# The lead-in of a hybrid attention and convolution layer: six column tiles per arriving row tile, modulation sums on TensorE, gate sums on VectorE

## The chip, the cores and the metric

The kernel runs on one core of a Trainium2 chip, as one program. The metric is the device time in microseconds (us) of one execution; lower is better. Three runs of the kernel before gave 544.35, 545.06 and 544.94 us, median 544.94. The engines are PE (TensorE), DVE (VectorE), ACT (ScalarE), POOL (GpSimd) and SP (SyncE, which here issues all DMAs).

## What is computed

One decoder layer over 1024 tokens with model width 1024, all in float32.

```python
shift, scale, gate = split(silu(c) @ w_ada + b_ada, 3)       # w_ada 1024 x 3072
h = rms_norm(x, norm_w) * (1 + scale) + shift                # 1024 tokens x 1024
q, k, v, gate_a, u, gate_b = split(h @ w_in)                 # 512,128,128,512,1024,512 columns
q, k = rope(rms_norm(q)), rope(rms_norm(k))                  # 8 query heads, 2 key heads, 64 wide
y_a = sliding_window_sink_attention(q, k, v, sinks) * silu(gate_a)   # window 128
a, g = split(u); z = a * sigmoid(g)                          # 512 channels each
z = silu(layer_norm(causal_depthwise_conv(z, width=31)))
y_b = z * silu(gate_b)
out = x + gate * (concat(y_a, y_b) @ w_out)
```

## The kernel before

Each product with a weight matrix is made of three matmuls on values split in a high and a low part (`three`, L529 to L533): ACT copies a weight piece to the high part (`w_hi`, L840 to L848), POOL subtracts it from the loaded piece for the low part (`w_lo`, L364 to L369). The activations `h` are split in the same way: ACT writes `h32` and its high part (`modulate`, L850), DVE subtracts (`split_h`, L1141).

The order on each engine is written out by hand, with semaphores between engines. The work falls into stages.

1. The lead-in. `x` arrives as eight tiles of 128 tokens; ACT sums squares (`sum_x`), POOL makes the reciprocal roots, DVE scales the rows, PE transposes them (`x_transposes`) into one of two banks of `tr`. The modulation needs, for each of eight groups `k` of 128 model channels, two columns of `silu(c) @ w_ada`: DVE adds up seven row tiles of a slab (`ada_sums`) and PE the eighth and the sum over partitions (`ada_cols`). Then ACT modulates the 512 tokens of the first half. As soon as `h` of group `k` is split, PE adds its share to four column tiles (each 128 channels by 512 tokens, 24 matmuls over eight groups), L548 to L561. After that come tiles 4 to 15, one after the other (L573 to L613), the second half of `x` being transposed inside tile 5. These 16 tiles are `a` and `g` of the convolution, for both halves of the tokens.
2. The gate sum. `silu(c)` times the last 1024 columns of `w_ada`: ACT scales eight pieces (`gate_product`), POOL adds seven of them up (L378 to L385).
3. The convolution. DVE turns a finished pair of tiles to `z` (`glu`, L1169) and runs 31 taps for each of four channel tiles, 124 instructions over 128x1024 (`taps`, L1179 to L1199). They are handed out in `tap_steps`: 68 steps, the first 6 and the last 6 of one tap, the others of two. `taps(n)` stands at fixed places of DVE's order.
4. The token stage, a loop over 128-token blocks: PE makes q, k, v, then a chain over DVE (`sum_squares`, L1228), POOL (`rms_qk`, `rope`), PE and ACT runs the attention, with taps between.
5. The gate columns, layer norm, and the output product, in PE's order from L757 on; `gdiag` (L1334) and the last taps stand in DVE's order there, and PE waits for them in `gate_row` and `ln_mean`.

SP issues the loads in the order in which they stand in its program; three buffers `raw` take the pieces of weights, and a load waits until the piece three before it has been used.

## Time and profile before

| | |
|---|---|
| device time, median of 3 runs | 544.94 us (544.35 to 545.06) |
| profiled execution, first to last instruction | 540.8 us, mean granted TensorE clock 0.943 |
| PE busy | 451.1 us (83%) in 2025 matmuls |
| DVE busy | 364.1 us (67%) in 395 instructions |
| POOL busy | 298.0 us (55%) in 214 |
| ACT busy | 191.0 us (35%) in 440 |

The profiled execution's own time is given by its span, 540.8 us; the median of the runs lies 4.1 us above it, which is what surrounds the first and the last instruction. Busy shares are means over all stages. Which engine sets the pace of a stage is read from the chain of waits and from the timelines of a stretch, where each row has its start in us from the span's start, the time to the end of the merged piece, the engine, the source line, what is written and read, and in brackets how long the engine sat idle before it and what released it.

### The profile page before, as it was taken

The page shows a single profiled execution, that of the slowest core. Times are in us where ns is not written, and L with a number is a line of the kernel's source. Part 1 is how long each engine was busy: PE and PEld are TensorE (multiplying, and loading weights), DVE is VectorE, ACT ScalarE, POOL GpSimd, SP SyncE. Part 2 cuts the span into 40 slices and gives each one's busy share as a digit, 9 for nine tenths or more (in the row PEclk, how much of TensorE's full clock was granted, in tenths as well). Part 3 has the DMA queues.
Part 4 walks back from the last instruction along what each step waited for, and adds up shares of the span by engine and source line. Part 5 has one row for each costly group of instructions (what it writes and reads, how often), then busy time and mean ns, then how long its engine had stood idle before and what let it go on. Part 6 is the DMA issues. An engine that isn't in the chain of part 4 may idle for free.

```text
span 540.8 us, 5555 instructions
## 1 busy us (share of the span) xinstructions
PE 451.1 (83%) x2025; PEld 340.1 (63%) x2025; DVE 364.1 (67%) x395; ACT 191.0 (35%) x440; POOL 298.0 (55%) x214
## 2 busy tenths in 40 slices
PE   0378899989598085689799699999889997899996
PEld 0267787868487074555565456675666775678885
DVE  0688733799999586888978987754977239913111
ACT  4233648422010014454645646841215224330000
POOL 1431102699160886888998998444403093496122
PEclk9998999999799687699999899999989999799999
DMA  7999400554100000000120202321112012234111
GB/s 244 292 275 323 159 2 6 189 155 122 44 0 6 1 5 6 5 2 5 55 67 1 58 22 49 70 79 39 37 41 78 1 57 98 79 116 157 58 40 58
DMA packets 46375, 41.94 MB, mean 78 GB/s; under 512 B 10425, under 2 KB 41197, under 8 KB 46348
## 3 DMA queue, kind: packets, MB, share of 16 engines
q1 hardware_dynamic: 46348, 41.59, 25.7%
q8 instruction: 16, 0.26, 0.2%
q14 instruction: 11, 0.09, 0.0%
HBM read 37.38 MB, written 4.19 MB: 77 GB/s over the span
## 4 chain that ended last, share of the span: by engine, by line
DVE 28%; POOL 27%; PE 27%; issue 11%; ACT 2%; SPq 2%; DMA 2%; POOLq 0%; ACTq 0%; DVEq 0%
DVE cacc L1195 12%; POOL rot L424 6%; PE pm L531 6%; PE pm L533 5%; PE pm L532 5%; POOL rsq L407 4%; POOL rot L421 4%; POOL xr L491 3%; DVE z L1195 2%; POOL wts L367 2%; POOL rot L426 2%; DMA slab<-in_w_ada 2%; DVE ada_acc L1126 2%; PE pv L672 2%; POOL h L473 1%
## 5 line engine op out<-in xcount | busy, mean ns | idle before, releaser
L367 POOL TENSOR_TENSOR wts<-raw,wts 128x1024 fp32r<-128x1024 f32 x30 | 82.2, 2756 | 93.6 <-ACT wts L847 93.6
L531 PE MATMUL pm<-h,wts 128*128 128x512 f32 x224 | 95.0, 424 | 14.4 <-DVE z L1174 5.4
L1195 DVE SCALAR_TENSOR_TENSOR cacc<-z,cw,cacc 128x1024 f32<-128x1024 f32 x60 | 101.8, 1743 | 0.2
L533 PE MATMUL pm<-h,wts 128*128 128x512 f32 x224 | 90.2, 403 | 0.0
L532 PE MATMUL pm<-h,wts 128*128 128x512 f32 x224 | 90.2, 403 | 0.0
L1195 DVE SCALAR_TENSOR_TENSOR z<-z,cw 128x1024 f32<-128x1024 f32 x60 | 85.8, 1466 | 0.1
L531 PEld LDWEIGHTS pm<-h,wts 128*128 128x128 f32 x224 | 43.9, 196 | 33.8 <-issue 8.3
L713 PE MATMUL pm<-wts,h 128*128 128x256 f32 (+1 forms) x128 | 49.0, 383 | 1.5 <-DVE z L1174 1.5
L533 PEld LDWEIGHTS pm<-h,wts 128*128 128x128 f32 x224 | 43.7, 195 | 9.8
L532 PEld LDWEIGHTS pm<-h,wts 128*128 128x128 f32 x224 | 44.1, 197 | 9.0 <-issue 0.8
L847 ACT ACTIVATE wts<-raw 128x1024 fp32r<-128x1024 f32 x30 | 30.7, 1054 | 49.5 <-PE pm L533 26.9
L714 PE MATMUL pm<-wts,h 128*128 128x256 f32 (+1 forms) x128 | 45.4, 355 | 0.0
L715 PE MATMUL pm<-wts,h 128*128 128x256 f32 (+1 forms) x128 | 45.4, 355 | 0.0
L491 POOL TENSOR_TENSOR xr<-xr,obuf 128x512 f32<-128x512 f32 x16 | 20.4, 1289 | 33.2 <-DVE obuf L1369 33.2
L713 PEld LDWEIGHTS pm<-wts,h 128*128 128x128 f32 x128 | 26.2, 204 | 15.0 <-issue 11.0
L424 POOL TENSOR_TENSOR rot<-qk,tab 128x256 f32<-128x256 f32 (+1 forms) x32 | 35.2, 1118 | 0.0
L385 POOL TENSOR_TENSOR gacc<-gacc,raw 128x1024 f32<-128x1024 f32 x7 | 19.2, 2745 | 26.1 <-ACT raw L906 25.5
L860 ACT ACTIVATE h<-tr,modB,modA 128x512 f32<-128x512 f32 (+1 forms) x32 | 22.5, 798 | 30.0 <-issue 19.6
L1369 DVE TENSOR_TENSOR obuf<-pm,gbc 128x512 f32<-128x512 f32 x9 | 6.2, 691 | 37.4 <-PE pm L787 24.7
L650 PE MATMUL ps<-kT,qT 64*128 64x256 f32 (+1 forms) x128 | 18.8, 415 | 12.9 <-DVE sel L1241 12.9
L785 PE MATMUL pm<-wts,h 128*128 128x512 f32 x72 | 28.6, 397 | 0.1
L787 PE MATMUL pm<-wts,h 128*128 128x512 f32 x72 | 28.0, 389 | 0.0
(179 smaller groups left out, 924.6 us busy)
## 6 DMA issues: line engine op xcount, KB each, us to landing
raw<-in_w_in SPq DMA_DIRECT2D x18, 512.0 KB, 4.8
slab<-in_w_ada SPq DMA_DIRECT2D x16, 512.0 KB, 7.5
xs<-in_x SPq DMA_DIRECT2D x8, 512.0 KB, 6.5
raw<-in_w_ada SPq DMA_DIRECT2D x8, 512.0 KB, 3.7
xr<-in_x SPq DMA_DIRECT2D x8, 512.0 KB, 3.4
out<-xr SPq DMA_DIRECT2D x16, 256.0 KB, 2.0
raw<-in_w_in SPq DMA_DIRECT2D x16, 128.0 KB, 2.7
raw<-in_w_out SPq DMA_DIRECT2D x8, 256.0 KB, 3.8
```

Of the source, the lines that this page charges most:

```text
L367: gp.tensor_tensor(wts[:, slot, 1, ks, :], raw[:, raw_at["w", i] % 3, :].rearrange("p (k n) -> p k n", k=4), wts[:, slot, 0, ks, :].bitcas ...
L424: last = gp.tensor_tensor(r2[:, :, :, lo:lo + 32], src[:, :, :, other:other + 32], si, ALU.mult)
L491: gp.tensor_tensor(xr[:, t, sl], xr[:, t, sl], obuf[:, i % 2, :], ALU.add).then_inc(g_fin, 1)
L531: pe.matmul(out, hi_w, hi_x, start=first, stop=False)
L532: pe.matmul(out, lo_w, hi_x, start=False, stop=False)
L533: return pe.matmul(out, hi_w, lo_x, start=False, stop=last)
L713: pe.matmul(o, x_hi, w_hi, start=(k == 0), stop=False)
L714: pe.matmul(o, x_hi, w_lo, start=False, stop=False)
L715: last = pe.matmul(o, x_lo, w_hi, start=False, stop=(k == KT - 1))
L785: pe.matmul(o, h[:, 0, k, ts], w[0], start=(k == 0), stop=False)
L847: act.activation(wts[:, slot, 0, ks, :], raw[:, r % 3, :].rearrange("p (k n) -> p k n", k=4), ACT.Copy).then_inc(a_hi, 1)
L1195: ins = dve.scalar_tensor_tensor(out=acc, in0=src, scalar=cw[:, i, j:j + 1], in1=acc, op0=ALU.mult, op1=ALU.add)
```

## The change

The weights of the first six column tiles come row tile by row tile (`early_hi`, `early_lo`: 768 columns of one group `k`), so that six tiles grow in the loop over `k` in place of four. The sums for the modulation go from DVE to PE: `ada_rows` multiplies `silu(c)`, spread to 32 columns, with the slab, four row tiles in four groups of 32 output partitions, for two groups `k` at a time (four times 512 columns in all, the first split in two calls of 256); ACT copies the rows out (`ada_copy`), and `ada_cols` adds four of them up with the vector `quad`. The slabs of the later three pairs are loaded 256 columns wide. `x` is loaded first; its second half is transposed from `k` = 4 on in the same loop, through one bank of `tr`, since the other holds a column tile. The ten remaining tiles come in pairs of `g` and `a`. The gate sum goes from ACT and POOL to eight instructions of DVE, ahead of the first tap. Before the token stage DVE now has 17 steps of taps where it had 19.

```diff
-        units = [(w_in, A0), (w_in, G0), (w_in, G0 + U), (w_in, A0 + U), (w_in, Q0), (w_in, Q0 + U), (w_in, K0),
-                 (w_in, GB0), (w_in, GB0 + U), (w_in, GA0), (w_in, GA0 + U),
-                 (w_out, U), (w_out, 0), (w_out, 2 * U), (w_out, 3 * U)]
-        slots = [1, 2, 3, 1, 2, 3, 1, 2, 3, 1, 2, 3, 1, 0, 2]
...
-        used = [10, 9, 12, 16, 31, 31, 32, 36, 40, 44, 48]
-
-        free = [0, 0, 0, used[0], used[1], used[2], used[3], used[4], used[5], used[6], used[7],
-                used[8], used[9], 0, used[10]]
-
-        pieces = [(0, 0), (1, 0), (0, 1), (1, 1)] + [(u, p) for u in range(2, len(units)) for p in range(2)]
-
-        raws = [("w", i) for i in range(6)] + [("g", i) for i in range(KT)] + [("w", i) for i in range(6, len(pieces))]
+        units = [(w_in, A0 + EARLY * P), (w_in, K0), (w_in, Q0), (w_in, Q0 + U), (w_in, GB0), (w_in, GB0 + U),
+                 (w_in, GA0), (w_in, GA0 + U), (w_out, U), (w_out, 0), (w_out, 2 * U), (w_out, 3 * U)]
+        slots = [0, 1, 2, 3, 2, 3, 1, 2, 3, 1, 0, 2]
+
+        free = [0, 10, 12, 14, 31, 31, 32, 36, 40, 44, 0, 48]
+
+        pieces = [(u, p) for u in range(len(units)) for p in range(2)]
+
+        raws = [("e", k) for k in range(KT)] + [("w", 0), ("w", 1)] + [("g", i) for i in range(KT)]
+        raws += [("w", i) for i in range(2, len(pieces))]
...
+        x_order = [(0, k) for k in range(4)]
+        for k in range(4, KT):
+            x_order += [(0, k), (1, k - 4)]
+        x_order += [(1, k) for k in range(4, KT)]
...
+            for t in range(4):
+                sp.dma_start(xs[:, t, :], x[0, t * P:(t + 1) * P, :]).then_inc(s_x[t], 16)
...
-            for t in range(4):
-                sp.dma_start(xs[:, t, :], x[0, t * P:(t + 1) * P, :]).then_inc(s_x[t], 16)
...
+                    if was == "g":
+                        sp.wait_ge(d_gp, n + 1)
+                    else:
+                        sp.wait_ge(g_lo, n + 1 + (KT if was == "w" else 0))
                 dst = raw[:, r % 3, :]
+                if kind == "e":
+                    for half, c0 in ((0, A0), (1, G0)):
+                        sp.dma_start(raw[:, r % 3, half * EARLY * P:(half + 1) * EARLY * P],
+                                     w_in[0, i * P:(i + 1) * P, c0:c0 + EARLY * P]).then_inc(s_raw[r % 3], 16)
+                    return
...
+            load_slab(0, 0, P, 0)
             load_raw(0)
+            load_slab(0, P, P, 1)
             load_raw(1)
-            load_slab(1)
+            load_slab(1, 0, 2 * P, 2)
             load_raw(2)
-            load_slab(2)
+            for t in range(4, NT):
+                sp.dma_start(xs[:, t, :], x[0, t * P:(t + 1) * P, :]).then_inc(s_x[t], 16)
             load_raw(3)
+            sp.wait_ge(p_arow, 2)
+            load_slab(2, 0, 2 * P, 3)
+            load_raw(4)
+            load_raw(5)
+            sp.wait_ge(p_arow, 3)
+            load_slab(3, 0, 2 * P, 4)
+            load_raw(6)
+            load_raw(7)
...
-            for k in range(3, KT):
-                load_slab(k)
-                if k == 3:
-                    load_raw(4)
-                else:
-                    t = k
-                    sp.dma_start(xs[:, t, :], x[0, t * P:(t + 1) * P, :]).then_inc(s_x[t], 16)
-                if k == 5:
-                    load_raw(5)
...
+                if raws[r - 1] == ("w", 1):
+                    sp.wait_ge(p_ada, KT)
+                    sp.dma_start(cwrows[0:TAPS, :], conv_w[0]).then_inc(s_cw, 16)
...
+            for k in range(3):
+                early_lo(k)
+            rms_x(1)
+            for k in range(3, KT):
+                early_lo(k)
...
-            w_lo(4)
-            w_lo(5)
-            rms_x(1)
-
-            for i in range(1, KT):
-                gp.wait_ge(a_gp, i + 1)
-                if i > 1:
-                    gp.wait_ge(g_gp, i)
-                ins = gp.tensor_tensor(gacc[:, :], gacc[:, :], raw[:, raw_at["g", i] % 3, :], ALU.add)
-                ins.then_inc(g_gp, 1 + (i == 1))
-            for i in range(6, 10):
+            for i in range(4):
                 w_lo(i)
...
+            def ada_rows(j, first, n, s):
+
+                if s == 0:
+                    pe.wait_ge(d_cact, 1)
+                    pe.wait_ge(a_cols, 1)
+                else:
+                    pe.wait_ge(d_ab, (0, 2, 4, 8, 12)[s])
+                pe.wait_ge(s_slab[s], 32)
+                for t in range(KT):
+                    q = 32 * (t % 4)
+                    o = pv[q:q + 32, :].rearrange("p (a n) -> p a n", a=2)[:, :, first:first + n]
+                    last = pe.matmul(o, cact[:, t:t + 1].to_broadcast([P, 32]), slab[:, j % 2, t, :, first:first + n],
+                                     start=(t < 4), stop=(t >= 4))
+                last.then_inc(p_arow, 1)
...
+                pe.wait_ge(a_arow, k + 1 if k < 2 else k // 2 + 2)
+                if k >= 2 and k % 2:
+                    pe.wait_ge(d_ab, 2 * k)
...
+                    last = pe.matmul(pv[:, part:part + 1], rowsb[:, k // 2 % 2, part, k % 2 * P:(k % 2 + 1) * P],
+                                     quad[:, :], start=True, stop=True)
                 last.then_inc(p_ada, 1)
...
-            early = [(pm[:, 0, :], 1, 0), (pm[:, 1, :], 1, P), (pm[:, 2, :], 0, 0), (ps[:, 0, :], 0, P)]
+            early = [(ps[:, 0, :], 0, P), (pm[:, 0, :], 0, 0), (ps[:, 1, :], 1, P), (pm[:, 1, :], 1, 0),
+                     (tr[:, 1, :], 2, P), (pm[:, 2, :], 2, 0)]
+
+            def early_extra(k, e):
+
+                if k >= 4 and e == 0:
+                    x_transposes(KT + k - 4)
+                if k < KT - 1 and e == (2 if k >= 4 else 0):
+                    x_transposes(k + 1)
+                if k == 0 and e == 1:
+                    ada_rows(0, P, P, 1)
+                if k == 0 and e == 3:
+                    ada_cols(1)
+                if k in (1, 3, 5):
+                    if e == 3:
+                        ada_rows((k + 1) // 2, 0, 2 * P, (k + 3) // 2)
+                    if e == 5:
+                        ada_cols(k + 1)
+                if k in (2, 4, 6) and e == 1:
+                    ada_cols(k + 1)
...
+                pe.wait_ge(d_hlo, x_order.index((0, k)) + 1)
+                pe.wait_ge(g_lo, k + 1)
+                for e, (o, ct, col) in enumerate(early):
+                    last = channel_step(o, ct, col, 0, k)
                     if k == KT - 1:
...
+                    early_extra(k, e)
...
+            def late_transposes(first):
+                def each(k):
+                    if k % 4 == 0:
+                        x_transposes(KT + first + k // 4)
+                return each
...
+            pe.wait_ge(g_lo, split_done(0))
+            channel_tile(pv[:, :], 3, P, 0, late_transposes(4))
             pe.wait_ge(a_tanh, 1)
-            channel_tile(6, pm[:, 0, :], 1, 0, 1)
+            channel_tile(ps[:, 0, :], 3, 0, 0, late_transposes(6))
...
+            channel_tile(ps[:, 1, :], 0, P, 1)
             pe.wait_ge(d_glu, 1)
-            channel_tile(8, pm[:, 2, :], 1, P, 1)
+            channel_tile(pm[:, 0, :], 0, 0, 1)
+            pe.wait_ge(a_tanh, 3)
...
+            pe.wait_ge(d_gp, KT)
+            pe.wait_ge(a_cols, 3)
...
+                if i == 0:
+                    act.wait_ge(p_ada, KT)
+                    act.wait_ge(a_ssx, NT)
...
+            early_hi(0)
+            ada_copy(0)
+            modulate(0, 0)
+            for k in range(KT):
+                if k < KT - 1:
+                    early_hi(k + 1)
+                if k in (1, 2):
+                    sum_x(2 * k + 2)
+                    sum_x(2 * k + 3)
+                if k == 0:
+                    ada_copy(1)
                 if k >= 4:
-                    sum_x(k)
-
+                    modulate(1, k - 4)
+                if k in (1, 3, 5):
+                    ada_copy((k + 3) // 2)
+                if k < KT - 1:
+                    modulate(0, k + 1)
+            w_hi(0)
+            w_hi(1)
...
-            tanh_g(0, 0, pm[:, 0, :], 0)
-            tanh_g(1, 0, pm[:, 1, :], 1)
-            for idx in range(KT, 2 * KT):
-                modulate(idx)
-                if idx == KT + 2:
-                    tanh_g(2, 0, ps[:, 1, :], 4)
-            tanh_g(3, 0, pv[:, :], 5)
...
-            for i in range(3):
-                gate_product(i)
-            tanh_g(0, 1, pm[:, 0, :], 6)
-            gate_product(3)
-            gate_product(4)
-            tanh_g(1, 1, pm[:, 2, :], 8)
-            for i in range(5, KT):
-                gate_product(i)
+            tanh_g(0, 0, ps[:, 0, :], 1)
+            tanh_g(1, 0, ps[:, 1, :], 3)
+            modulate(1, 4)
+            tanh_g(2, 0, tr[:, 1, :], 5)
+            modulate(1, 5)
+            tanh_g(3, 0, pv[:, :], 7)
+            modulate(1, 6)
+            modulate(1, 7)
+            act.wait_ge(p_rows, 2)
...
+            tanh_g(0, 1, ps[:, 1, :], 9)
+            w_hi(2)
+            w_hi(3)
+            tanh_g(1, 1, tr[:, 1, :], 11)
+            w_hi(4)
+            w_hi(5)
+            tanh_g(2, 1, pv[:, :], 13)
             w_hi(6)
             w_hi(7)
-            tanh_g(2, 1, pm[:, 0, :], 10)
-            w_hi(8)
-            w_hi(9)
-            tanh_g(3, 1, pm[:, 1, :], 11)
-            for i in range(10, 14):
-                w_hi(i)
+            tanh_g(3, 1, ps[:, 0, :], 15)
...
+            dve.wait_ge(d_cact, 2)
             ada_finish(0)
+            split_h(0, 0)
             for k in range(KT):
-                split_h(k)
-                if k + 1 < KT:
+                if k == 3:
+                    dve.wait_ge(g_rsx, 2)
+                    for t in range(4, NT):
+                        normalize_x(t)
+                if k >= 4:
+                    split_h(1, k - 4)
+                if k < KT - 1:
                     ada_finish(k + 1)
-                if k + 2 < KT:
-                    ada_sums(k + 2)
-            dve.wait_ge(g_rsx, 2)
-            for t in range(4, NT):
-                normalize_x(t)
-            for idx in range(KT, 2 * KT):
-                split_h(idx)
+                    split_h(0, k + 1)
...
+
+            def gate_sum(i):
+
+                r = raw_at["g", i]
+                dve.wait_ge(s_raw[r % 3], raw_due[r])
+                src = raw[:, r % 3, :]
+                if i == 0:
+                    dve.wait_ge(p_xT, 16)
+                    ins = dve.tensor_scalar(gacc[:, :], src, cact[:, 0:1], None, ALU.mult)
+                else:
+                    dve.wait_ge(d_gp, i)
+                    ins = dve.scalar_tensor_tensor(out=gacc[:, :], in0=src, scalar=cact[:, i:i + 1], in1=gacc[:, :],
+                                                   op0=ALU.mult, op1=ALU.add)
+                ins.then_inc(d_gp, 1)
+
+            glu(0, 0, pm[:, 0, :], 2, 1)
+            glu(1, 0, pm[:, 1, :], 4, 2)
+            split_h(1, 4)
+            glu(2, 0, pm[:, 2, :], 6, 3)
+            split_h(1, 5)
+            split_h(1, 6)
+            glu(3, 0, ps[:, 0, :], 8, 4)
+            split_h(1, 7)
+            for i in range(KT):
+                gate_sum(i)
             dve.wait_ge(a_cols, 3)
-            glu(0, 0, pm[:, 2, :], 2, 1)
-            glu(1, 0, ps[:, 0, :], 3, 2)
-            glu(0, 1, pm[:, 1, :], 7, 5)
+            glu(0, 1, pm[:, 0, :], 10, 5)
             taps(6)
-            glu(1, 1, ps[:, 0, :], 9, 6)
-            taps(6)
-            glu(2, 0, pm[:, 2, :], 12, 3)
-            taps(2)
-            glu(2, 1, pm[:, 0, :], 13, 7)
-            taps(2)
-            glu(3, 0, pm[:, 1, :], 14, 4)
-            taps(2)
-            glu(3, 1, pm[:, 2, :], 15, 8)
+            glu(1, 1, pm[:, 1, :], 12, 6)
+            taps(5)
+            glu(2, 1, pm[:, 2, :], 14, 7)
+            taps(5)
+            glu(3, 1, ps[:, 1, :], 16, 8)
             taps(1)
```

On PE, the boundary between two groups `k` of the loop. Before, the matmuls of the modulation and the transposes for group `k` + 1 stand ahead of the matmuls of group `k`:

```order
L531 MATMUL ps<-h,wts 128x512
L532 MATMUL ps<-h,wts 128x512
L533 MATMUL ps<-h,wts 128x512
L508 MATMUL tr<-ident,xs 128x128 [waits a_h32]
L508 MATMUL tr<-ident,xs 128x128 x3
L525 MATMUL ps<-cact,slab 128x1 [waits d_ada,s_slab0,d_ab]
L526 MATMUL ps<-ones,ada_acc 128x1
L525 MATMUL ps<-cact,slab 128x1
L526 MATMUL ps<-ones,ada_acc 128x1
L531 MATMUL pm<-h,wts 128x512 [waits d_hlo]
```

Now, at the end of group 1 and the start of group 2 (L565 to L567 are the three matmuls, L549 `ada_rows`, L559 `ada_cols`):

```order
L549 MATMUL pv<-slab,cact 32x512 [waits s_slab2,d_ab]
L549 MATMUL pv<-slab,cact 32x512 x7
L565 MATMUL tr<-h,wts 128x512
L566 MATMUL tr<-h,wts 128x512
L567 MATMUL tr<-h,wts 128x512
L565 MATMUL pm<-h,wts 128x512
L566 MATMUL pm<-h,wts 128x512
L567 MATMUL pm<-h,wts 128x512
L559 MATMUL pv<-quad,rowsb 128x1 [waits a_arow]
L559 MATMUL pv<-quad,rowsb 128x1
L565 MATMUL ps<-h,wts 128x512 [waits g_lo,d_hlo]
```

The columns of group 2 are made by the last matmuls of group 1, and the next instruction of PE waits for `h` of group 2, which is made from them. The same stands at the end of groups 3 and 5; the columns of groups 3, 5 and 7 stand after the second tile of groups 2, 4 and 6.

On DVE, from the last splits of `h` to the taps. Before:

```order
L1145 TENSOR_TENSOR h<-h_63,h 128x512 [waits a_h32] x8
L1166 MEMSET z 128x4x30 [waits p_ada]
L1174 SCALAR_TENSOR_TENSOR z<-z,pm 128x512 [waits a_tanh,p_main,a_cols]
L1174 SCALAR_TENSOR_TENSOR z<-z,ps 128x512 [waits a_tanh,p_main]
L1174 SCALAR_TENSOR_TENSOR z<-z,pm 128x512 [waits a_tanh,p_main]
L1191 TENSOR_SCALAR cacc<-z,cw,cols 128x1024 [waits d_glu,d_link]
L1195 SCALAR_TENSOR_TENSOR cacc<-z,cw,cacc 128x1024 [waits d_conv] x5
```

Now (L1211 `glu`, L1183 `split_h`, L1248 and L1251 the gate sum, L1228 the first tap):

```order
L1211 SCALAR_TENSOR_TENSOR z<-z,ps 128x512 [waits a_tanh,p_main]
L1183 TENSOR_TENSOR h<-h_65,h 128x512 [waits a_h32]
L1248 TENSOR_SCALAR gacc<-raw,cact 128x1024 [waits p_xT,s_raw1]
L1251 SCALAR_TENSOR_TENSOR gacc<-raw,cact,gacc 128x1024 [waits d_gp,s_raw2]
L1251 SCALAR_TENSOR_TENSOR gacc<-raw,cact,gacc 128x1024 [waits d_gp,s_raw0]
L1251 SCALAR_TENSOR_TENSOR gacc<-raw,cact,gacc 128x1024 [waits d_gp,s_raw1]
L1251 SCALAR_TENSOR_TENSOR gacc<-raw,cact,gacc 128x1024 [waits d_gp,s_raw2]
L1251 SCALAR_TENSOR_TENSOR gacc<-raw,cact,gacc 128x1024 [waits d_gp,s_raw0]
L1251 SCALAR_TENSOR_TENSOR gacc<-raw,cact,gacc 128x1024 [waits d_gp,s_raw1]
L1251 SCALAR_TENSOR_TENSOR gacc<-raw,cact,gacc 128x1024 [waits d_gp,s_raw2]
L1211 SCALAR_TENSOR_TENSOR z<-z,pm 128x512 [waits a_tanh,p_main,a_cols]
L1228 TENSOR_SCALAR cacc<-z,cw,cols 128x1024 [waits d_glu,d_link]
```

The first tap stood behind the eighth column tile; it now stands behind the tenth and behind the eight instructions of the gate sum, the first of which stands behind the eighth tile.

## Rows read from the trace of the kernel before

**Rows 1.** Chain of waits: start us, us, what; whole span.

```profile
97.59 0.70 DVE z L1174
...
408.68 1.10 PE ps L733 x2
409.77 0.86 PE ps L734 x2
...
423.26 1.85 PE ps L744 x16
```

**Rows 2.** Timeline of PE, lead-in.

```profile
31.64 0.79 PE L531 MATMUL pm<-h,wts 128*128 128x512 f32 x1 [0.53 <-DVE h L1145]
...
36.07 0.48 PE L532 MATMUL ps<-h,wts 128*128 128x512 f32 x1
...
57.11 0.60 PE L508 MATMUL tr<-ident,xs 128*128 128x128 f32 x4
...
102.83 0.39 PE L531 MATMUL ps<-h,wts 128*128 128x512 f32 x1
...
108.27 0.39 PE L531 MATMUL pm<-h,wts 128*128 128x512 f32 x1
```

**Rows 3.** Timeline of all engines, start of the lead-in.

```profile
6.36 1.06 ACT L838 ACTIVATE junk<-xs 128x1024 f32<-128x1024 f32 x1 [1.51 <-DMA xs<-in_x]
...
11.63 0.19 ACT L838 ACTIVATION_READ_ACCUMULATOR junk<-xs 128x1 f32 x1
...
16.05 1.11 PE L508 MATMUL tr<-ident,xs 128*128 128x128 f32 x4 [11.70 <-DVE xs L1110]
...
29.04 0.21 DVE L1137 SCALAR_TENSOR_TENSOR modA<-pv,bs,cols 128x1 f32<-128x1 f32 x1
...
29.41 1.45 ACT L860 ACTIVATE h<-tr,modB,modA 128x512 f32<-128x512 f32 x2 [3.65 <-DVE modB L1139]
```

**Rows 4.** Timeline of DVE, first glu of the taps to the token stage.

```profile
100.82 14.64 DVE L1195 SCALAR_TENSOR_TENSOR cacc<-z,cw,cacc 128x1024 f32<-128x1024 f32 x5
...
142.98 4.86 DVE L1195 SCALAR_TENSOR_TENSOR cacc<-z,cw,cacc 128x1024 f32<-128x1024 f32 x4
...
162.49 0.67 DVE L1174 SCALAR_TENSOR_TENSOR z<-z,pm 128x512 f32<-128x512 f32 x1
...
165.56 9.64 DVE L1195 SCALAR_TENSOR_TENSOR cacc<-z,cw,cacc 128x1024 f32<-128x1024 f32 x8
175.12 0.81 DVE L1228 TENSOR_REDUCE ssq<-rot 128x10 f32<-128x640 f32 x1
```

**Rows 5.** Groups of instructions by line, POOL, 98.4 to 175.1 us.

```profile
L367 POOL TENSOR_TENSOR wts<-raw,wts 128x1024 fp32r<-128x1024 f32 x8 | 25.5, 3218 | 15.0 <-ACT wts L847 15.0
L385 POOL TENSOR_TENSOR gacc<-gacc,raw 128x1024 f32<-128x1024 f32 x5 | 14.4, 2884 | 4.4 <-ACT raw L906 4.0
```

**Rows 6.** Timeline of POOL, two low parts in a row.

```profile
19.53 4.66 POOL L367 TENSOR_TENSOR wts<-raw,wts 128x1024 fp32r<-128x1024 f32 x2 [6.31 <-ACT wts L847]
```

**Rows 7.** DMA issues: transfer, count, size, median us to landing.

```profile
raw<-in_w_ada SPq DMA_DIRECT2D x8, 512.0 KB, 3.7
```

**Rows 8.** Timeline of DVE, the last taps.

```profile
382.09 8.19 DVE L1195 SCALAR_TENSOR_TENSOR z<-z,cw 128x1024 f32<-128x1024 f32 x5
390.20 3.35 DVE L1334 TENSOR_TENSOR gdiag<-ident,gcol 128x1024 f32<-128x1024 f32 x1
...
396.13 3.92 DVE L1195 SCALAR_TENSOR_TENSOR z<-z,cw 128x1024 f32<-128x1024 f32 x3
403.38 0.69 DVE L1273 SCALAR_TENSOR_TENSOR obuf<-obuf,pm 128x512 f32<-128x512 f32 x1 [3.33 <-ACT obuf L1004]
...
404.71 2.60 DVE L1195 SCALAR_TENSOR_TENSOR z<-z,cw 128x1024 f32<-128x1024 f32 x2
407.35 1.22 DVE L1285 TENSOR_TENSOR lnB<-z 128x1024 f32<-128x1024 f32 x1
```

**Rows 9.** Waits of PE, 330 to 541 us: us in total, times, longest us.

```profile
PE tr L723 <- DVE gdiag L1334: 3.8, 1, 3.8
```

285 lines of the change are left out of this document (120 added, 165 removed).

## The prediction

> **What bounds the kernel now.** I read the chain of waits first. In the lead-in it passes from PE to DVE at 97.59 us, where the `glu` of the eighth column tile frees the taps [rows 1], and the timeline of DVE shows the taps without a pause from there to the first `sum_squares` of the token stage at 175.12 [rows 4]. From then on the same loop follows in both kernels. So the lead-in has two terms: when PE has finished the tiles that DVE waits for, and how long DVE needs from there to `sum_squares`. The last `glu` of the 16 tiles is at 162.49 [rows 4], so PE has them all done well before that. A faster PE behind the eighth tile is therefore worth nothing; only DVE's start and DVE's load count. The third place is the end of the taps: PE waits 3.8 us for `gdiag` [rows 9], which stands behind taps in DVE's order, and then runs `ln_mean` at 408.68 [rows 1], 0.1 us after DVE has written `lnB` at 408.57 [rows 8]. Both have no slack, so taps that are left for later are paid there.
>
> **DMA.** In the schedule below the loop waits nowhere for a slab: it loads the same bytes of x and of the slabs as the loop before, in larger descriptors, and comes to the last ones later. I cost the descriptors at nothing (bounds: 2 us either way); a higher rate would only give an idle queue.
>
> **Start of the first tile.** Before, ACT summed the x tiles as they landed, from 6.36 to 11.82 [rows 3]. Now the vectors come behind x in the queue and their copy stands ahead of the sums in ACT's order, so the four sums, 1.06 + 0.19 us each, run in one block of 5.0 us. It may begin as early as 6.36 or as late as 11.8; the shift of their end is thus between -0.4 and +5.0 us. I take +3.1, above the middle, since the last of the vectors is issued behind four large tiles. The first transposes then start at 16.05 + 3.1 = 19.2 and take 1.1 [rows 3]. Then `ada_rows` for 256 columns: the row that answers is the sums of squares of the layer norm, 16 matmul instructions of 32 output rows by 512 columns, four groups side by side, 1.85 us [rows 1]; half the columns at the slow clock is 1.85 again. Copy of the rows by ACT 0.5, the columns 0.9. From the first DVE instruction of the modulation (29.04) to the first matmul of the tiles (31.64) it took 2.6 us [rows 2, 3]: two small instructions, two of ACT in 1.45, the split. Sum: 19.2 + 1.1 + 1.85 + 0.5 + 0.9 + 2.6 = 26.1, where before it was 31.64. This part gains 5.5.
>
> **The loop over eight groups.** A tile of 24 matmuls takes 108.27 - 102.83 = 5.44 us, so one matmul 0.227 [rows 2]. Six tiles are 18 matmuls a group, 4.08, eight groups 32.6. In the loop stand eleven transposes of four, 0.60 each [rows 2]: 6.6. `ada_rows` three times in full and once in half: 3 x 1.85 + 0.9 = 6.5 [rows 1]. The columns seven times; four small instructions, nearest row the transposes at 0.60: 4.2. The first ten matmuls run at the lower of the two clock levels, 4.43 us where 2.27 would do [rows 2]: 2.2. Work of PE: 52.1.
> To this come waits. The columns of groups 2, 4 and 6 are the last instructions of the group before, and the next one waits for what is made from them: the 2.6 us of above, three times, 7.8. `h` of group 1 comes 1.1 late behind its rows, copy and columns. Group 3 waits 1.0 for its low parts: POOL makes them behind the second `rms_x`, and that behind the last two x sums of ACT. The other groups have 1.4 us or more of matmuls after their columns and lose about nothing. Waits: 9.9. The loop ends at 26.1 + 52.1 + 9.9 = 88.1.
>
> **To the eighth tile.** The next tile wants the two pieces of the fourth slot. ACT copies them after the last modulation of the loop, POOL then needs 4.66 for the two low parts [rows 6]. The transposes for that modulation end 1.28 us into group 7, which lasts 4.68; 1.45 of ACT, 1.2 for the copy, 4.66 of POOL: a wait of 1.28 + 7.3 - 4.68 = 4.0. No other work of PE can pass it. Two tiles 10.9, four transposes 2.4: the eighth tile ends at 88.1 + 4.0 + 10.9 + 2.4 = 105.4. Before: 97.6. Six tiles instead of four in the loop don't help DVE, because the eighth tile is as many matmuls away in both, and the three pair boundaries have no other work behind them.
>
> **DVE from the eighth tile to the token stage.** `glu` and a split, 1.4. The gate sum: three pieces are there, a tap-like instruction takes 4.86 / 4 = 1.21 [rows 4]; each further piece is loaded into a buffer that has just been read, 3.7 us to landing [rows 7]. With three buffers the eight sums end 12.6 after they begin (1.2 + 3.8 + 1.2 for the fourth, and the seventh and eighth a round later; no more than 9.7 if the loads hid). By then the tenth tile, 10.9 + 0.4 behind the eighth, is done. So the taps start at 105.4 + 14.0 = 119.4, where before it was 98.4.
> Then 36 taps in place of 40, since four (two steps) are left for later. 36 x 1.21 = 43.6, four `glu` of 0.6, 0.1 for `gcol`: 46.2.
> And POOL. Before, 77.5 us (97.59 to 175.12) held 40 taps and five `glu`, 51.6 by these prices; 25.9 are what taps lost beside POOL: five taps that took 14.64 in place of 6.1 [rows 4] are the plain case. POOL had 13 large instructions in that time [rows 5] and two small groups for the rotary tables; at 1.2 for each of the latter, 1.8 us for each large one. Now there are six (low parts of three units): 6 x 1.8 + 2.4 = 13.2. Bounds: 0 to 2.9 us for each, the latter being the mean time of one there.
> DVE: 46.2 + 13.2 = 59.4, so `sum_squares` is at 119.4 + 59.4 = 178.8 against 175.1: 3.7 later. The gate sum on DVE (12.6) costs more than the five sums of POOL cost it (5 x 1.8 = 9.0).
>
> By the Trainium skill, page "SBUF — State Buffer", on who interferes with whom, a VectorE instruction with two SBUF inputs and a GpSimd instruction that reads SBUF take a shared port pair as an exclusive lock, and the loser blocks for the whole instruction. The trace agrees in kind: `glu`, with one input in PSUM, keeps its 0.67 [rows 4] beside POOL, while taps grow. In size the rule would charge each low part with its full time alone, 4.66 / 2 = 2.33 [rows 6], in place of my 1.8.
>
> **The end of the taps.** Four taps more lie behind the token stage's first. Up to step 61 a step holds two taps. Before `gdiag` DVE had five taps (382.09 row), now six: PE waits 1.2 longer. Behind it three and two, now four and four: 3 x 1.21 = 3.6 more, of which the idle 3.33 before the `glu`-like gate at 403.38 hides 1.2 [rows 8]. `lnB` comes 3.6 later in all, and `ln_mean` with it; behind that everything is fed by PE or by that result. +3.6 (bounds 0, if DVE's pauses swallow it, and 4.9).
>
> **Sum.** 3.7 + 3.6 = 7.3. The profiled execution becomes 540.8 + 7.3 = 548.1; it stands 4.1 below the median of the runs, so 544.94 + 7.3 = 552.2 us.
>
> **Rivals.**
> The loop runs at PE's pace (faster). Place: the pair boundaries and the piece of the fourth slot. If ACT, DVE and POOL, freed of `ada_sums`, deliver before PE has drained its queue, 9.9 + 4.0 us go: 538.3. It decides from an eighth tile before 105.4 - 7.3 = 98.1. For it: the two small DVE instructions no longer stand behind slab sums. Against: the order, in which nothing lies between the columns and the wait.
> The taps lose less beside POOL (faster). With 0.3 us for each large instruction, as if POOL always lost, 9 less: 543. For it: ACT's copies come in pairs with tiles between, so POOL works in short bursts. Against: 14.64 for five taps.
> The exclusive lock at full price (slower): six times 0.5 more, 555.4, a mechanism of the same taps; this is the page's rule above.
> The rows of the modulation do not overlap on PE: 16 x 0.43 [rows 1] = 6.9 instead of 1.85, three and a half times: +17.6, 569.8. Against: exactly this form ran in 1.85.
> No change: half of the boundary waits vanish and the pauses of DVE hide the last taps, about 545.
>
> **How the numbers follow.** Less than 0.2% (1.1 us) can't be told from no change in this kernel. Forecast 0.48, own range 547 to 558. PE's pace 0.14, taps less slowed 0.12, lock in full 0.12, no overlap 0.06, no change 0.08 (of which 0.02 fall on the faster side). Faster 0.28, same 0.06, slower 0.66. The range of 8 in 10 reaches from 539, just above the full gain of the first rival, to 562, which takes the upper bound of the start and the lock together.
>
> **What the profile after would show.** Right: first tile matmul near 26; waits of 2 to 3 us ahead of groups 2, 4 and 6 for the split; a wait of about 4 for POOL's low parts behind the loop; the eighth tile near 105; eight gate sums in some 12 us with waits for the loads; `sum_squares` near 179 with DVE busy before it; `ln_mean` waiting for `lnB`. Wrong: an eighth tile before 98, or PE waiting for nothing at the boundaries; or `sum_squares` later than 190, which would mean rows that don't overlap.

## The result, and the profile after

The changed kernel takes 557.74 us (median of four runs, 555.36 to 558.38), the kernel before on the same chip 544.64: a ratio of 1.0231, 95% interval 1.0211 to 1.0252. The forecast was 552.2 with a range of 539 to 562. Measured once more on another occasion it gave 1.0272 (1.0249 to 1.0294), so two occasions can differ by 0.4%; of experiments that were measured on different occasions only larger differences are read. Two runs of the experiments, 592.34 us of the kernel before with its taps moved and 889.86 of the second measurement, lie far above the others of their kernel and are in no ratio.

The profiled execution has a span of 556.5 us against 540.8, 15.7 longer; the medians differ by 13.1, as single executions of one kernel lie 2 to 3 us apart. The chain of waits after, at the end of the taps (start us, us, what; "..." marks lines left out, here and below):

```profile
412.93 9.43 issue
422.36 2.04 PE ps L787 x2
...
438.88 1.85 PE ps L798 x16
```

The first `ln_mean` matmul stood at 408.68, its successor at 423.26 [rows 1]: 13.7 and 15.6 later now. Behind it nothing more is lost. In the lead-in and the token stage the timeline says where the rest arises (start us, us to the end of the merged piece, engine, line, written<-read, in brackets idle time and what ended it):

```profile
10.62 0.32 PE L524 MATMUL pv<-ident,vrows 52*128 52x52 f32 x1 [10.62 <-DMA vrows<-in_ln_b]
...
11.34 1.04 ACT L892 ACTIVATE junk<-xs 128x1024 f32<-128x1024 f32 x1
...
17.57 1.80 POOL L392 TENSOR_TENSOR wts<-raw,wts 128x768 fp32r<-128x768 f32 x1
17.63 4.28 DVE L1171 TENSOR_SCALAR xs<-xs,rsx 128x1024 f32<-128x1024 f32 x4 [5.44 <-POOL rsx L388]
...
29.19 0.80 PE L565 MATMUL ps<-h,wts 128*128 128x512 f32 x1 [2.73 <-DVE h L1183]
...
48.82 0.50 PE L565 MATMUL ps<-h,wts 128*128 128x512 f32 x1 [2.64 <-DVE h L1183]
...
64.76 0.79 PE L565 MATMUL ps<-h,wts 128*128 128x512 f32 x1 [2.64 <-DVE h L1183]
...
66.20 1.05 PE L535 MATMUL tr<-ident,xs 128*128 128x128 f32 x4
...
97.74 0.63 PE L535 MATMUL tr<-ident,xs 128*128 128x128 f32 x4 [3.94 <-issue]
...
112.35 0.69 DVE L1211 SCALAR_TENSOR_TENSOR z<-z,ps 128x512 f32<-128x512 f32 x1 [3.74 <-PE ps L567]
...
117.89 1.28 DVE L1251 SCALAR_TENSOR_TENSOR gacc<-raw,cact,gacc 128x1024 f32<-128x1024 f32 x1 [0.79 <-DMA raw<-in_w_ada]
...
127.40 0.68 DVE L1211 SCALAR_TENSOR_TENSOR z<-z,pm 128x512 f32<-128x512 f32 x1
...
146.07 14.26 DVE L1232 SCALAR_TENSOR_TENSOR cacc<-z,cw,cacc 128x1024 f32<-128x1024 f32 x8
...
185.44 0.81 DVE L1284 TENSOR_REDUCE ssq<-rot 128x10 f32<-128x640 f32 x1
...
382.02 1.28 DVE L1329 SCALAR_TENSOR_TENSOR gb<-gb,pm 128x512 f32<-128x512 f32 x2 [13.05 <-ACT gb L1065]
...
395.61 9.40 POOL L400 TENSOR_TENSOR wts<-raw,wts 128x1024 fp32r<-128x1024 f32 x2 [12.19 <-ACT wts L904]
...
398.78 1.21 DVE L1390 TENSOR_TENSOR gdiag<-ident,gcol 128x1024 f32<-128x1024 f32 x1
...
411.83 9.16 DVE L1232 SCALAR_TENSOR_TENSOR z<-z,cw 128x1024 f32<-128x1024 f32 x4
421.03 1.22 DVE L1341 TENSOR_TENSOR lnB<-z 128x1024 f32<-128x1024 f32 x1
```

Read beside the rows of before: the vectors land at 10.62, and the sums of x begin only then, where they began at 6.36 [rows 3]. The first tile starts at 29.19 (31.64 before [rows 2]) and gives 2.4 us back; the eighth tile is done at 112.35 (97.59 [rows 1]), 14.8 later; `sum_squares` is at 185.44 (175.12 [rows 4]), 10.3 later. DVE thus needs 4.5 less from the eighth tile to the token stage, gate sum and all, which is not enough. `gdiag` takes 1.21 in place of 3.35 [rows 8], and PE no longer waits 3.8 for it [rows 9] but 0.7. Then four taps take 9.16 us and `lnB` comes at the end of them.

```profile
PE ps L565 <- DVE h L1183: 13.2, 8, 2.7
PE tr L535 <- issue: 3.9, 1, 3.9
...
PE ps L787 <- issue: 9.4, 1, 9.4
PE tr L777 <- DVE gdiag L1390: 0.7, 1, 0.7
```

These are the waits of PE in the lead-in and behind 340 us (us in total, times, longest). The first row is the waits ahead of the eight groups: 2.73 at the start of the first, 2.64 at each of the three pair boundaries, 2.5 at the other four together. The second is the wait for the fourth slot's low parts. "issue" in a chain or a wait means that the profile has no event to put it down to; that `lnB` ends the 9.4 is read from the times: it ends at 422.25, `ln_mean` begins at 422.36. The ledger: +14.8 up to the eighth tile, -4.5 on DVE, -0.8 in the token stage, -3.1 at `gdiag`, +7.3 ahead of `ln_mean`, +1.9 inside it, +0.1 behind: 15.7. The 7.3 is a net: the wait ahead of `ln_mean` itself grew from 0.5 to 9.4, by 8.9, while PE took 1.6 less between `gdiag` and it, as the four matmuls on `gdiag` and the first one behind them took 1.98 and 0.80 in place of 2.79 and 1.42.

### The profile page after: what moved, and what is told of

Its sections match the earlier page's. It is cut to its first block, busy times and chain, and to the rows that moved or that the text cites. A ratio compares the mean times of both kernels' runs of the same rounds, so it can differ in the third digit from the quotient of the medians.

```text
span 556.5 us, 5600 instructions
## 1 busy us (share of the span) xinstructions
PE 452.6 (81%) x2073; PEld 334.8 (60%) x2073; DVE 334.9 (60%) x339; ACT 185.5 (33%) x439; POOL 282.0 (51%) x214
## 4 chain that ended last, share of the span: by engine, by line
PE 28%; DVE 25%; POOL 25%; issue 13%; ACT 4%; DMA 3%; SPq 1%; POOLq 0%; ACTq 0%; DVEq 0%
DVE cacc L1232 10%; POOL rot L450 5%; PE pm L565 4%; PE pm L566 4%; PE pm L567 4%; POOL rsq L433 3%; POOL xr L517 3%; POOL rot L447 3%; DVE z L1232 3%; POOL wts L400 3%; ACT h L930 2%; POOL rot L452 2%; DMA raw<-in_w_ada 2%; PE pv L549 2%; PE pv L728 2%
## 5 line engine op out<-in xcount | busy, mean ns | idle before, releaser
L400 POOL TENSOR_TENSOR wts<-raw,wts 128x1024 fp32r<-128x1024 f32 x24 | 68.8, 2882 | 75.5 <-ACT wts L904 75.5
L1232 DVE SCALAR_TENSOR_TENSOR cacc<-z,cw,cacc 128x1024 f32<-128x1024 f32 x60 | 91.7, 1573 | 0.2
L565 PE MATMUL pm<-h,wts 128*128 128x512 f32 x176 | 73.7, 418 | 3.4 <-POOL wts L400 3.1
L566 PE MATMUL pm<-h,wts 128*128 128x512 f32 x176 | 69.7, 396 | 0.0
L567 PE MATMUL pm<-h,wts 128*128 128x512 f32 x176 | 69.6, 396 | 0.0
L565 PEld LDWEIGHTS pm<-h,wts 128*128 128x128 f32 x176 | 33.6, 191 | 19.1 <-issue 8.3
L567 PEld LDWEIGHTS pm<-h,wts 128*128 128x128 f32 x176 | 33.6, 191 | 7.4
L566 PEld LDWEIGHTS pm<-h,wts 128*128 128x128 f32 x176 | 33.7, 192 | 6.3 <-issue 0.5
L392 POOL TENSOR_TENSOR wts<-raw,wts 128x768 fp32r<-128x768 f32 x8 | 15.1, 1890 | 40.5 <-ACT wts L910 40.5
L1183 DVE TENSOR_TENSOR h<-h,h 128x512 fp32r<-128x512 f32 x16 | 12.0, 751 | 36.1 <-ACT h L930 36.1
L904 ACT ACTIVATE wts<-raw 128x1024 fp32r<-128x1024 f32 x24 | 24.2, 1052 | 27.1 <-PE pm L567 12.6
L565 PE MATMUL ps<-h,wts 128*128 128x512 f32 x48 | 20.9, 435 | 13.2 <-DVE h L1183 13.2
L706 PE MATMUL ps<-kT,qT 64*128 64x256 f32 (+1 forms) x128 | 19.6, 429 | 13.6 <-DVE sel L1297 13.6
L839 PE MATMUL pm<-wts,h 128*128 128x512 f32 x72 | 28.6, 397 | 0.6 <-POOL h L499 0.6
```

The costliest lines, as they stand in the source:

```text
L400: gp.tensor_tensor(wts[:, slot, 1, ks, :], raw[:, raw_at["w", i] % 3, :].rearrange("p (k n) -> p k n", k=4), wts[:, slot, 0, ks, :].bitcas ...
L565: pe.matmul(out, hi_w, hi_x, start=first, stop=False)
L566: pe.matmul(out, lo_w, hi_x, start=False, stop=False)
L567: return pe.matmul(out, hi_w, lo_x, start=False, stop=last)
L839: pe.matmul(o, h[:, 0, k, ts], w[0], start=(k == 0), stop=False)
L1232: ins = dve.scalar_tensor_tensor(out=acc, in0=src, scalar=cw[:, i, j:j + 1], in1=acc, op0=ALU.mult, op1=ALU.add)
```

## The experiments

The first four each undo or shift one thing in the changed kernel, and ran together; the kernel before took 543.26 there. The changed one was not run beside them: by its first ratio it would take 555.8, by its second 558.0. What an edit is worth in the median is therefore known to some 2 us; its place is read from the traces, against the changed kernel's.

**Vectors ahead of x.**

```diff
-            for t in range(4):
-                sp.dma_start(xs[:, t, :], x[...]).then_inc(s_x[t], 16)
             for vec, n in (...):
                 sp.dma_start(vrows[...], ...).then_inc(s_vec, 16)
+            for t in range(4):
+                sp.dma_start(xs[:, t, :], x[...]).then_inc(s_x[t], 16)
```

> The changed kernel with the six small vector loads ahead of the first four tiles of x again, as in the kernel before; nothing else. Theory (the lead-in is one serial chain up to the eighth column tile, so a late start is paid in full): the sums of x run while x lands, the first transposes start near 16 us instead of 21.96, the eighth tile ends near 106 to 107 instead of 112.35, and the span is 5 to 6 us shorter, about 551. Rival (the loop waits for data, x first was needed): the loop catches up by waiting for slabs or pieces, the eighth tile stays within 1.5 us of 112.35 and the time within 1.5 us of the changed kernel's.

Measured: 552.75 (551.52 to 554.56), ratio 1.0176 (1.0145 to 1.0206). Its timeline:

```profile
4.05 0.32 PE L524 MATMUL pv<-ident,vrows 52*128 52x52 f32 x1 [4.05 <-DMA vrows<-in_ln_b]
...
120.92 0.68 DVE L1211 SCALAR_TENSOR_TENSOR z<-z,pm 128x512 f32<-128x512 f32 x1
```

The vectors land at 4.05 in place of 10.62; the first tile starts at 24.30 (4.9 earlier), the eighth is done 6.0 earlier, `sum_squares` comes 6.7 earlier at 178.70 and the span is 6.4 shorter (3.1 in the median by the first ratio, 5.3 by the second). The start is on the path with its full length; the eighth tile gains 1.1 more than the start, and behind none of the three waits of 2.64 were matmuls slow in this trace.

**Columns two triples earlier in their group.**

```diff
-                    if e == 3:
+                    if e == 1:
                         ada_rows((k + 1) // 2, 0, 2 * P, (k + 3) // 2)
-                    if e == 5:
+                    if e == 3:
                         ada_cols(k + 1)
```

> The changed kernel with ada_rows of groups 1, 3 and 5 after the second tile and the columns of the next group after the fourth, in place of the fourth and the last. Theory (the three waits of 2.64 us at the pair boundaries are only a matter of order): the waits ahead of groups 2, 4 and 6 fall below 0.5 us each, the eighth tile comes 7 to 8 us earlier, near 104.5, and the span is 7 to 8 us shorter. Rival (the wait is set by ACT and POOL, not by PE's order): the waits stay, now for the sums of x on ACT or the low parts of POOL, and less than 3 us is gained.

Measured: 553.11 (551.63 to 553.66), ratio 1.0175 (1.0152 to 1.0199). PE's timeline has, at the groups 2, 4 and 6:

```profile
47.12 0.50 PE L565 MATMUL ps<-h,wts 128*128 128x512 f32 x1 [1.15 <-DVE h L1183]
...
61.69 0.50 PE L565 MATMUL ps<-h,wts 128*128 128x512 f32 x1 [1.15 <-DVE h L1183]
...
76.78 0.50 PE L565 MATMUL ps<-h,wts 128*128 128x512 f32 x1 [1.15 <-DVE h L1183]
```

The three waits of 2.64 are down to 1.15, not gone as expected: what now stands behind the columns is the share of two tiles, six matmuls of 0.227 or 1.4 us, and the chain from the columns to `h` is longer. That is 4.5 us. The eighth tile is 6.3 earlier, the span 5.1 shorter (2.7 or 4.9 in the median). Part of the other 1.8 us is the clock: from 55 to 70 us the changed kernel had a mean granted clock of 0.89 of full speed, this one 1.00. Behind the second wait of 2.64 the first matmul took 0.79 and the transposes 1.05 in place of 0.60; behind the three of 1.15 it took 0.50.

**The fourth slot's copies ahead of the last modulation.**

```diff
                 if k < KT - 1:
                     modulate(0, k + 1)
-            w_hi(0)
-            w_hi(1)
+                if k == KT - 2:
+                    w_hi(0)
+                    w_hi(1)
```

> The changed kernel with ACT's two copies of the fourth slot's pieces after the modulation of group 7 of the first half, ahead of the one of group 3 of the second half. Theory (the 3.94 us before the seventh tile are ACT's order): PE does not wait there, or under 0.5 us, and the eighth tile comes 3.5 to 5 us earlier, the clock after it included (the two tiles behind the wait ran at a granted clock of 0.88). Rival (the pieces or the low parts are late anyway): the wait stays above 2 us.

Measured: 553.41 (550.89 to 554.51), ratio 1.0170 (1.0133 to 1.0206). Waits of PE:

```profile
PE tr L535 <- issue: 0.3, 1, 0.3
```

The wait of 3.9 is down to 0.3, the eighth tile is 4.6 earlier, `sum_squares` 4.9, the span 3.7 (2.4 or 4.6 in the median). The wait came from ACT's order, as expected.

**Two more steps of taps in DVE's pause.** In iteration 10 of the token stage DVE stands idle for 13.05 us.

```diff
                 if n >= 10:
-                    taps(2)
+                    taps(4 if n == 10 else 2)
```

> The changed kernel with two more steps of taps (four instructions, about 4.9 us) at the place of DVE's order where it then sat idle for 13.05 us; four taps fewer are left for the end. Theory (the end of the taps is on the path: PE waits 9.4 us in ln_mean for lnB and then runs at the slow clock): ln_mean no longer waits, or under 2 us, and the span is 7 to 9 us shorter, sum_squares staying at 185.4. Rival (the wait in ln_mean only stands where PE would wait later for layer norm anyway): the wait goes, but under 3 us is gained.

Measured: 551.13 (549.77 to 554.39), ratio 1.0152 (1.0114 to 1.0190). Waits of PE:

```profile
PE tr L777 <- DVE gdiag L1390: 3.8, 1, 3.8
PE ps L787 <- issue: 0.5, 1, 0.5
```

The lead-in is nearly the same (`sum_squares` 184.11, 1.3 earlier). The wait of 9.4 is 0.5, but the wait for `gdiag` is back at 3.8, so the net between the two waits is 5.8. The span is 7.4 shorter, the median 4.7 (6.9 by the second ratio). The last taps are a second place that counts.

The next four ran together, the kernel before at 544.02.

**The four edits in one kernel.** The diffs are those above.

> The four edits of the runs before in one kernel, on top of the changed one: vectors ahead of x in the queue, columns two matmul triples earlier in their group, the fourth slot's copies ahead of the last modulation, two more steps of taps in DVE's pause. Alone they brought the sum_squares 6.7, 6.4 and 4.9 us forward, and the last one took 8.9 us from PE's wait ahead of ln_mean. Theory (one serial chain up to the eighth tile, and a separate end of the taps): the first three add up, eighth tile at 112.35 - 6.0 - 6.3 - 4.6 = 95.5, sum_squares near 168, and with the end relieved the span is 556.5 - 18 - 7 = 531 to 534, a median of 534 to 538, so under the kernel before. Rival (the gains overlap: once PE is earlier, the loads of the slabs, of the early weights or of w_ada's gate rows end last instead): eighth tile at 100 to 104, waits of PE for a slab or of DVE for raw, a median of 541 to 546.

Measured: 536.37 (535.32 to 536.61), ratio 0.9851 (0.9833 to 0.9870). DVE's timeline:

```profile
96.56 0.69 DVE L1212 SCALAR_TENSOR_TENSOR z<-z,ps 128x512 f32<-128x512 f32 x1 [3.74 <-PE ps L567]
...
168.28 0.80 DVE L1285 TENSOR_REDUCE ssq<-rot 128x10 f32<-128x640 f32 x1
```

The eighth tile is 15.8 earlier (the single edits add to 16.9), `sum_squares` 17.2 earlier (18.0 by the sum of three). The spans of the four single edits are shorter by 22.6 in all, this one by 22.9. The medians say the same if the second ratio holds for the changed kernel (21.7 and 22.4 us), less well with the first (12.8 and 20.2). The gains add, and the loads do not take over. Three small orders in the lead-in and one at the end were the difference between 2.3% slower and 1.5% faster than before.

**The kernel before with its taps moved.**

```diff
                 if n >= 10:
-                    taps(2)
+                    taps({10: 6, 11: 1, 12: 1}.get(n, 2))
```

> The kernel before, with taps alone moved: six steps in place of two in the 13 us pause of DVE, one in place of two in each of the two iterations that follow. Four taps less stand ahead of gdiag and four less behind it. Theory (both places without slack in the kernel before, as the prediction said): PE's wait of 3.8 for gdiag goes, and the 0.5 ahead of ln_mean; 540 to 541 median against 544.9, ratio 0.992 to 0.994. Rival (gdiag's time of 3.35 comes from POOL beside it and ln_mean has other inputs that come last): same within 0.2%.

Measured: 543.79 (ten runs), ratio 0.9990 (0.9974 to 1.0007): no difference. Timeline of DVE and, in the last row, waits of PE:

```profile
357.50 22.22 DVE L1195 SCALAR_TENSOR_TENSOR z<-z,cw 128x1024 f32<-128x1024 f32 x12
379.64 1.27 DVE L1273 SCALAR_TENSOR_TENSOR gb<-gb,pm 128x512 f32<-128x512 f32 x2
...
PE pm L531 <- DVE gb L1273: 4.4, 1, 4.4
```

The wait for `gdiag` did go, and came back in another place. Twelve taps took 1.85 each, beside seven instructions of POOL in that stretch, two low parts among them, so they ran beyond the pause and the gate behind them was late; PE waited 4.4 for that. The verdict is the rival's, the reason is neither's. The pause of 13 us doesn't hold eight more taps: they cost 17.4 here (22.22 for twelve against 4.82 for four).

**One gate sum in place of eight.**

```diff
-            for i in range(KT):
-                gate_sum(i)
+            gate_sum(0)
```

> The changed kernel with seven of the eight gate sums and their loads left out (the gate is then wrong in its value, not in its shape). In its trace the eight take 13.9 us between the eighth tile's glu and the first taps. Theory A (the prediction's: all of it on the path): the taps start at 127.4 - 12.6 = 114.8 and sum_squares comes 12.6 earlier, at 172.8. Theory B (they mostly stand beside PE's ninth and tenth tile, which the taps need in this order of tiles, since the first row of z has its second half only with the tenth, where the order before had it with the seventh and eighth): the taps start when the tenth tile ends, at 123.9, 3.5 earlier; sum_squares at 178 to 182, less if POOL's low parts, whose loads no longer stand behind the gate's rows, end before the taps begin. If B holds, the order of the tiles and not DVE's gate sum is what holds the taps back.

Measured: 554.41 (553.07 to 555.02), ratio 1.0183 (1.0162 to 1.0205). DVE's timeline:

```profile
123.79 0.69 DVE L1211 SCALAR_TENSOR_TENSOR z<-z,pm 128x512 f32<-128x512 f32 x1 [9.56 <-PE pm L567]
...
181.49 0.80 DVE L1283 TENSOR_REDUCE ssq<-rot 128x10 f32<-128x640 f32 x1
```

Seven sums are left out with their loads, so the gate is wrong in its values. The span is 3.8 shorter. DVE now waits 9.56 us for PE's tenth tile: the taps start 3.6 earlier, so of the 13.9 us of the gate sum only 3.6 were on the path. Theory B holds. The order of the tiles gives the first row of `z` its second half with the ninth and tenth tile, while the order before had it within the first eight. The prediction compared the eighth tile of both kernels, and noted that the tenth is ready when the gate sum ends, without seeing that this makes the gate sum nearly free and the tile order dear.

**Tiles in the order in which DVE wants them.** Behind the loop come the second halves of the first three pairs, then both halves of the fourth; four gate sums stand ahead of the first taps, four between them. ACT's and DVE's orders follow, and two of the last four groups of transposes move into the last group of the loop; the cuts show PE's tiles alone.

```diff
-            channel_tile(pv[:, :], 3, P, 0, late_transposes(4))
-            channel_tile(ps[:, 0, :], 3, 0, 0, late_transposes(6))
-            channel_tile(ps[:, 1, :], 0, P, 1)
-            channel_tile(pm[:, 0, :], 0, 0, 1)
+            channel_tile(pv[:, :], 0, P, 1, late_transposes(6))
+            channel_tile(ps[:, 0, :], 0, 0, 1)
+            channel_tile(ps[:, 1, :], 1, P, 1)
+            channel_tile(pm[:, 0, :], 1, 0, 1)
...
+            channel_tile(pv[:, :], 3, P, 0)
+            channel_tile(pm[:, 2, :], 3, 0, 0)
             channel_tile(ps[:, 0, :], 3, P, 1)
             channel_tile(ps[:, 1, :], 3, 0, 1)
```

> The changed kernel with the ten tiles behind the loop in another order: second halves of the first, second and third pair, then both halves of the fourth. The last transposes stand two each in the last group and the first of these tiles, four gate sums ahead of the first taps and four between them. Nothing then waits for the fourth slot at the end of the loop, and the first row of z is whole after the eighth tile in place of the tenth. Theory B of the run above: loop end unchanged near 93.7, no wait of 3.9, eighth tile near 105, taps start near 106 in place of 127.4; the taps then wait for the twelfth tile at most; sum_squares near 169 (105 + four gate sums 4.8 + 59), 16 earlier, a median of 540 to 545. Rival (the taps lose what they gain: they run beside all of POOL's low parts and wait for glu of the second pair or for the loads): sum_squares at 176 or later, 548 or more.

Measured: 547.42 (546.88 to 549.83), ratio 1.0070 (1.0043 to 1.0096). DVE's timeline:

```profile
110.71 0.68 DVE L1214 SCALAR_TENSOR_TENSOR z<-z,ps 128x512 f32<-128x512 f32 x1
...
129.37 18.61 DVE L1235 SCALAR_TENSOR_TENSOR cacc<-z,cw,cacc 128x1024 f32<-128x1024 f32 x8
...
173.70 0.81 DVE L1290 TENSOR_REDUCE ssq<-rot 128x10 f32<-128x640 f32 x1
```

The taps start 16.7 earlier and `sum_squares` comes 11.7 earlier; the difference is the four gate sums of 1.2 that now stand among the taps. The time lies between the two expectations (540 to 545, 548 or more), `sum_squares` too. The start came at 110.7 in place of 106. PE finished the eighth tile at 109.6 and not at 105, since transposes and short waits for ACT's modulation stand at the end of the loop and the seventh tile began at 97.0; DVE's first four gate sums, with 1.8 of wait for a load, ended 1.1 later still. The taps lose as much to POOL as in the changed kernel: 63.0 us from their start to `sum_squares`, less 4.8 for four gate sums, is 58.2 against 58.0 (with one `glu` more). This order also takes away the wait of 3.94, because the fourth slot's tiles now come later, so the 11.7 are not the price of the two tiles alone.

The last four ran together, the kernel before at 544.05.

**That order with the edits of the lead-in and of the end.** The vectors, the columns and the order above; and of the taps five steps in iteration 10, one in iteration 12.

```diff
                 if n >= 10:
-                    taps(2)
+                    taps({10: 5, 12: 1}.get(n, 2))
```

> The order of tiles of the run that made the first row of z whole first, with the vectors ahead of x, the columns two triples earlier, and taps moved (five steps in place of two in DVE's pause, one in place of two in the iteration ahead of gdiag). Theory (the chain up to the taps is serial and each term counts in full, and the last taps are a second place): taps start at 110.7 - 11 = 99.7, sum_squares near 163, ln_mean's wait of 9.4 gone; a median of 528 to 532, some 5 under the kernel with the four edits (536.4). Rival (with the taps that early, DVE or the tiles behind hit something else: the sixteenth tile, or the tile of Q and K that sum_squares needs, or the DMA of gate rows): sum_squares stays at 167 or later, 534 or more.

Measured: 523.37 (522.85 to 524.13), ratio 0.9618 (0.9597 to 0.9640). DVE's timeline and PE's waits:

```profile
98.13 0.68 DVE L1214 SCALAR_TENSOR_TENSOR z<-z,ps 128x512 f32<-128x512 f32 x1
...
161.13 0.81 DVE L1290 TENSOR_REDUCE ssq<-rot 128x10 f32<-128x640 f32 x1
...
PE ps L790 <- issue: 0.5, 1, 0.5
...
PE tr L780 <- DVE gdiag L1396: 0.2, 1, 0.2
```

This is 3.8% faster than the kernel before, and below the 528 to 532 expected. `sum_squares` is 14.0 earlier than before [rows 4], 3.6 come from the wait for `gdiag`, which is gone though `gdiag` itself takes 3.42 here, and the last 2.0 of the 19.6 by which the span is shorter than that of before were not followed up. The taps start at 98.1, just where they started before; what the change is worth is that DVE gets from there to `sum_squares` in 63.0 us in place of 77.5 [rows 1, 4]. Between them lie six low parts of POOL in place of 13 large instructions [rows 5]; at 2.0 each (25.9 us over 13) that is 14.0 less, an estimate from rows that comes close to the 14.5 measured. The four taps fewer and the four gate sums more, 1.2 us each, cancel.

**The same taps at the end, on the kernel with four edits.** The diff is the same one.

> The four edits together, with the taps of the end laid out otherwise: five steps in place of four in the pause, of which 5.5 us were still idle, and one step in place of two in the iteration ahead of gdiag. PE still waited 3.7 there. Theory (gdiag stands behind taps in DVE's order, each counts): gdiag comes 2.4 earlier and the wait falls to 1.3 or less, 533.5 to 535 against 536.4. Rival (the taps run 0.6 longer each beside POOL in the pause, push the gate and PE's tile behind it, as six steps did in the kernel before): 536 to 538, a wait of PE for gb.

Measured: 530.05 (528.74 to 531.40), ratio 0.9733 (0.9711 to 0.9755), 6.3 us under the version with four steps in the pause, which was measured on another occasion; the spans differ by 3.9. The wait for `gdiag` is 0.2 in place of 3.7, so the theory's place is right and its size too small: ten taps in the pause took 15.63 us and still left 2.38 idle. Five steps in all fit here, and six ran over in the kernel before.

This kernel and the one before it in this text ran together and lay out the last taps alike, and neither has the wait of 3.9. What sets them apart is the order of tiles and of the gate sums: 523.37 against 530.05 us, `sum_squares` at 161.13 against 169.34.

**POOL's low parts cut small.** The six low parts beside the first taps work on 4 of 256 columns.

```diff
-                gp.tensor_tensor(wts[:, slot, 1, ks, :], ...
+                n = 4 if 2 <= i < 8 else U
+                gp.tensor_tensor(wts[:, slot, 1, ks, 0:n], ...
```

> The changed kernel with the six low parts that POOL makes beside the first taps cut to 4 of 256 columns (the products of those units then lack their correction). The lead-in's 36 taps and four glu are worth 46.2 alone and took 58.0 in its trace. Theory (the taps lose the missing 11.8 to POOL's instructions on the same memory): taps start unchanged at 127.4, sum_squares at 127.4 + 46.2 + some 2.4 for the rotary tables = 176, 9.4 earlier; each low part costs the taps 1.6. Rival (the taps are slower for another reason, such as the loads of raw or ACT's copies that land in the same time): sum_squares at 182 or later.

Measured: 545.41 (ten runs), ratio 1.0036 (1.0015 to 1.0057). DVE's timeline:

```profile
125.75 0.68 DVE L1212 SCALAR_TENSOR_TENSOR z<-z,pm 128x512 f32<-128x512 f32 x1
...
136.40 9.65 DVE L1233 SCALAR_TENSOR_TENSOR cacc<-z,cw,cacc 128x1024 f32<-128x1024 f32 x8
...
171.42 0.80 DVE L1285 TENSOR_REDUCE ssq<-rot 128x10 f32<-128x640 f32 x1
```

Eight taps take 9.65 where they took 14.26, and the whole stretch 45.67 in place of 58.04, close to the 46.2 of the prediction for taps alone. `sum_squares` comes 14.0 earlier, more than the 9.4 expected; 1.7 of it was there before the taps. The low parts cost DVE 12.4, 2.06 each; the rotary tables, still there, cost nothing that can be seen. ACT made its six copies and the pieces were loaded as before, so they are not the cause. Even without this loss the changed kernel is not ahead of the kernel before.

**The changed kernel once more.**

> The changed kernel as it is, for a second measurement beside the others: 1.021 to 1.025 of the kernel before, the eighth tile at 112.4, sum_squares at 185.4, PE's wait ahead of ln_mean 9.4.

Measured: 559.16 (four of five runs 558.26 to 559.66), ratio 1.0272, a little above the 1.021 to 1.025 expected. Gate sum, taps and tail repeat (taps start at 127.76, `sum_squares` at 185.82, 9.4 ahead of `ln_mean`); the eighth tile is at 113.43, 1.1 later than in the first measurement.

## Why the prediction was right, and where it was off

The direction, the mechanism and the range held: a lead-in whose PE leg gets longer by waits, a DVE leg that is shorter, and taps that are pushed to the end. By its own steps:

- **Start of the first tile**: forecast 26.1, measured 29.19. The shift of the sums was taken as 3.1 with an upper bound of 5.0; they end at 16.19, 4.4 later than before, since the vectors landed at 10.62 and the sums began at 11.34, close to the latest that the forecast had allowed for (11.8). And the four normalisations took 4.28, against 2.74 in the kernel before, where nothing ran on POOL; the first early low part of POOL, new in this kernel, begins at the same time. That collision was not in the sum. The trace of the first experiment has the two apart (normalisations from 14.28, the low part from 17.28), and they take 2.74 again.
- **The loop**: forecast 52.1 of work and 9.9 of waits, to 88.1. It ended at 93.8, 64.6 after its start, 2.6 more than forecast. The waits inside it are 13.2 less the first 2.73, so 10.5. The three of 2.64 are the forecast's 2.6, and `ada_rows` took 1.92 for 1.85. The other 2.0 are work of PE, and most of it is one stretch at a low clock: the matmuls and transposes from 64.76 to 68.12, 3.36 us at a granted clock of 0.54 (second row below), are the same as those from 48.82 to 50.76, which took 1.94. That is 1.4.
- **To the eighth tile**: the wait of 4.0 is 3.94. The two tiles and four transposes took 14.6 in place of 13.3, since the granted clock was at 0.61 for the first 4.3 us behind that wait (the lower level, 1.2 of 2.4 GHz, for most of them) and 1.00 after. The windows view of after (stretch, its length, busy time and instructions of PE, its weight loads, DVE, ACT and POOL, then PE's granted clock as a share of full speed, DMA share, GB/s):

```profile
55.00:70.00 15.00, 12.36 (x65) 8.90 (x66) 5.89 (x10) 4.32 (x7) 3.32 (x2) 0.89 0.31 92
...
64.76:68.12 3.36, 3.36 (x11) 2.75 (x12) 0.00 (x0) 0.83 (x2) 1.83 (x1) 0.54 0.04 10
97.74:102.08 4.34, 4.34 (x15) 3.49 (x15) 1.29 (x2) 1.94 (x3) 0.00 (x0) 0.61 0.54 167
102.08:112.35 10.27, 10.27 (x53) 8.23 (x51) 1.39 (x2) 4.84 (x7) 0.00 (x0) 1.00 0.01 2
...
422.36:428.00 5.64, 5.64 (x9) 2.58 (x10) 1.19 (x3) 0.00 (x0) 0.00 (x0) 0.66 0.22 50
```

- **The gate sum**: forecast 12.6, measured 13.9, with 3.8 of waits for its loads in four pieces. As a term it was sized well, as a cause it was not: only 3.6 of it were on the path. The step that failed is "the eighth tile", taken as the same event in both kernels; the taps of this one need the tenth. That hurts the explanation more than the number: the taps start at 127.4 with all eight sums and at 123.8 with one.
- **The taps**: forecast 59.4 from their start, measured 58.0. Six times 1.8 plus 2.4 for the tables was 13.2; it was 12.4 and all of it low parts, 2.06 each. Two errors of opposite sign: with nothing for the tables, the forecast's own 25.9 over 13 instructions would have been 2.0 each. By the Trainium skill, page "SBUF — State Buffer", on who interferes with whom, a VectorE instruction with two SBUF inputs and a GpSimd instruction that reads SBUF exclude each other for the whole length of one. The run with small low parts agrees in kind; its 2.06 lies midway between the prediction's 1.8 and the 2.33 that a low part takes alone.
- **The end of the taps**: forecast +3.6 in all, measured +5.4 (-3.1 at `gdiag`, +7.3 ahead of `ln_mean`, +1.9 in it, +0.1 behind, less the 0.8 of the token stage). The forecast had `gdiag` 1.2 later and `lnB` another 2.4. In fact `gdiag` took 1.21 for 3.35 although POOL was at a low part then: that one, from 395.61, took 6.60 us in place of 2.33, so here POOL waited and DVE did not. In the kernel before `gdiag` lost 2.1 beside such a low part. Then the last four taps took 9.16 us for what is 4.9 alone, beside POOL's next two low parts, in the timeline of POOL:

```profile
414.16 5.75 POOL L400 TENSOR_TENSOR wts<-raw,wts 128x1024 fp32r<-128x1024 f32 x2 [9.15 <-ACT wts L904]
```

The place was right; the size hangs on which of DVE's instructions POOL meets and on which of the two then waits, and the forecast had no term for that. Its upper bound of 4.9 was too low.

In the rivals: the loop at PE's pace is refuted by the waits at the boundaries; taps less slowed by the 2.06 each; no overlap of the rows by `ada_rows` in 1.92; "no change" by the four edits, which show each boundary and the last taps on the path. The full lock is as far off as the forecast in the size of a low part (0.27 us above, 0.26 below), and the time that it would add (3 us) is not what made up the 5.5 between forecast and result: the taps took 1.4 less than forecast. The parts of the gap are +3.1 start, +2.6 loop, +1.2 tiles, +1.1 gate sum, -1.4 taps and +1.8 at the end: 8.4 in the profiled execution. Against the medians 2.9 of it fall away, since the profiled execution of before lay 4.1 under its median and that of after 1.2. The 4.1 is not what surrounds the first and the last instruction, as the part ahead of the prediction has it: in every run that has both numbers the time is 1.7 above the span, and the other 2.4 are an execution faster than the median. That these 2.9 took a third off the error was luck, and so was it that the two errors in the taps cancel.

One reading of rows needs a word too. The first ten matmuls were put at the lower clock level by their pace, 4.43 us where 2.27 would do [rows 2]; the profile's clock row says 1.00 there, in both kernels, so the pace alone shows it.

## What to carry to other kernels

Before two orders of tiles are compared by "the n-th tile", ask which tile the next engine's first instruction needs: here the same count hid two tiles of 5.4 us, and of the gate sum that seemed to stand in the way 3.6 of 13.9 us were paid. A rebuilt stage that loses can be one whose parts are good and whose seams are not: four edits of a few lines each, all found as single waits in PE's and DVE's rows, turned 2.3% slower into 1.5% faster, and three of them with the other tile order into 3.8% faster. When work is moved into an idle stretch of one engine, price it at what it costs beside the engine that is busy there, not alone: ten taps in place of four fitted where DVE had been idle for 13 us, twelve did not.

## What the runs showed of the hardware that was not expected

- Six small loads (2 to 12 KB) issued behind four of 512 KB on the same queue landed at 10.62, issued ahead of them at 4.05. The first load of x was then issued at 2.94 in place of 0.78 and took 3.4 in place of 3.3, so x lands some 2 us later, but its last sum begins at 11.69 in place of 15.04. By the Trainium skill, page "DMA: Bandwidth & Descriptors", on two DMAs through the same engine, the descriptors of a queue start in order; the 6.6 us agree with it.
- Twice the bytes landed in the same time: the median time to landing of a slab load is 7.5 us for 1024 KB in rows of 1 KB and was 7.5 for 512 KB in rows of 512 B, while a raw piece of the gate rows takes 4.4 in place of 3.7 [rows 7]. How much of either is the size of the rows and how much the queue is not shown; in the changed kernel PE waited for no slab.
- The same pause of PE doesn't always cost clock. Of the changed kernel's three pauses of 2.64 at the pair boundaries only the second had slow matmuls behind it (0.79 and 0.63 us, against 0.50 and 0.39); in the second measurement it was the first, and with the vectors first none. The pauses of 3.9 had them in all seven traces that have one, those of 1.15 in none. Behind the pause of 9.4 `ln_mean` ran at a granted clock of 0.66 and took 5.6 in place of 3.7.
- The four normalisations read one tensor from SBUF each and still took 4.28 us beside one low part of POOL of 1.80, 2.29 of it in one of them, against 2.74 without it, while `glu`, with its second input in PSUM, kept its 0.68 throughout.
